# First unit of the up projection in a fused decoder layer: where its weight sums lie, when its weights are split, and where the norm's statistics stand

## The chip, the core and the metric

One core of a Trainium2 chip runs the whole kernel. The metric is the time of one execution on the device, in microseconds (us); the runs agree within some tenths of a per cent.

## What is computed

One decoder layer over 576 tokens (512 of a prompt and 64 of eight short sequences), width 1024. Three branches of token mixing are gated, summed and sent through `w_out`; then comes the part that this change touches:

```python
x = x + merged @ w_out
a, b = jnp.split(_rmsnorm(x, g_ffn) @ w_up, 2, axis=-1)   # w_up: 1024 x 5632
x = x + (jax.nn.silu(a) * b) @ w_down                      # w_down: 2816 x 1024
```

After it a final RMSNorm gives the output. All is float32, to float32's accuracy.

## The kernel before

**Products in three passes.** TensorE multiplies float32r, so each operand is split into a high part (ScalarE copies to float32r) and a low part (VectorE subtracts). A product is hi times hi, hi times lo and lo times hi. Weights arrive as panels of 128x1024, two buffers in turn (`w_raw`, `w_hi`, `w_lo`); `split_hi` (ACT, L730) and `split_lo` (DVE, L1240) prepare a panel while TensorE works on the one before. SyncE (SP) issues the loads in an order written out by hand; `load_w` waits until the buffer's former panel was split.

**w_out** is eight panels n = 0 to 7 of 48 matmuls each. After each panel DVE adds the result to the residual (L1696, which also frees the accumulator), and ACT and DVE make from it what the next stage needs: the tile times the norm's gain (L1135), seven combinations of tiles with high and low parts (L1139 to L1150 on ACT, L1701 to L1721 on DVE), and the squares' sum for the norm (L1123, L1277). Tiles are taken in such an order that two panels, n = 2k and 2k + 1, give one k of the up projection.

**The up projection** has 22 units; the first has the number `QK`. A unit multiplies two panels of `w_up` in seven products (j = 0 to 6) of 12 matmuls of 288 columns: a scheme of the Strassen-Winograd kind, which takes seven products of half panels where plain multiplication takes eight. Products 1 to 4 take sums and differences of half panels: `pair_s(1..4)`. For the first unit POOL makes these four (`first_sums`, L1895), for later ones DVE (`pair_sums`, L1375). `hi_of` (ACT, L836) and `lo_of` (DVE, L1394) split the seven operands; `first_lows` (L1400) gathers the first unit's on DVE: part 0 is j = 0, 1, part 1 is j = 2, 3, 4, part 2 is j = 5, 6. Sums 3 and 4 of every unit lie in `w_sum`, which has the bytes of `w_lo`, so the first unit's can't be written until w_out's last panels but one is multiplied (L1903).

The seven products share three accumulator banks, so ACT copies products 0, 1 and 2 out (`product_copy`, L846): product 2 on TensorE waits for copy 0, product 3 for copy 1, product 4 for copy 2 (L2176), and product 6 for two additions of DVE (L1746, L1751). Products 0 and 1 wait until w_out's last two accumulators are free, and k = 3 of each first product waits for the last tiles (`X_READY`).

**The norm's statistics.** The per-token scale is not needed before the first unit's results: TensorE sums the squares over the channels (`norm_stats`, L2058, ten matmuls of one column), DVE adds epsilon (L1249), POOL takes the power (L1829), DVE makes diagonal matrices (L1253), TensorE spreads them (`norm_bcast`, L2072), and ACT copies them out (`rms_out`, L750). Each engine runs its own list in order. On the first unit these lists are:

```python
PE:  product 0, 1, norm_stats, 2, 3, norm_bcast, 4, 5, 6           # L2491
DVE: first_lows(QK, 2), norm_stats, then up_unit(QK): lo_of(0, QK+1), pair_sums(1, QK+1), ...
ACT: hi_of(5), hi_of(6), then up_unit(QK): copy 0, hi_of(0, QK+1), copy 1, hi_of(1, QK+1), copy 2, ...
```

`hi_of(1, QK+1)` waits for `pair_sums(1, QK+1)`, and DVE's `norm_stats` for TensorE's and for POOL's power.

**down** has 24 panels. Its second panel is split by ACT (L1190) and DVE (L1772) at the end of the last up unit, ahead of the tiles `g_hi_tile`, `g_lo_tile` (k = 3 to 21) which the first down panel takes one by one.

Of the kernel before, what the change touches and what calls it, by code (L numbers as in the profile page):

```python
# [30 lines left out]
KT = D // P  # L31
# [28 lines left out]
FIRST = {}  # L60
# [12 lines left out]
QK = FIRST_PAIR["up"]  # L73
STREAM_AT = {"qk": FIRST["v"], "up": FIRST["down"], "down": FIRST["down"] + 2 * QK + 2 * FT}

NJ = 7
KH = KT // 2
KW = KH * P
# [29 lines left out]
def decoder_layer(nc, xT, memT, w_stream, page_table, cache_k, cache_v, mem_k, mem_v, consts,  # L108
# [3 lines left out]
    with ctx:  # L112
# [162 lines left out]
        def early_unit(i):  # L275

            return isinstance(i, int) and i < QK

        def pair_bank(j, i, s):

            a = 1 if early_unit(i) and i >= SWAP else 0
            return {"x": acc[a][:, s, 0:HT], "z": acc[1 - a][:, 0, 0:HT], "w": acc[1 - a][:, 1, 0:HT]}[BANK_OF[j]]
# [15 lines left out]
            return pair_at(j, i, w_lo, w_lo_q, w_lo_b)  # L298

        def pair_s(j, i):  # L300
            return w_sum[:, j - 3, :] if j >= 3 else (w_sum_q if early_unit(i) else w_sum_b)[:, j, :]

        def pair_part(j, i, s):
# [235 lines left out]
        def _(sp):  # L539
# [5 lines left out]
            def stream(start, end, off=2 * QK):  # L545
                with sp.Fori(start // 2, end // 2) as i:
                    for u in range(2):
                        load_w(2 * i + u, u, off)
# [151 lines left out]
            for c in range(4):  # L700
# [1 line left out]
                load_w(FIRST["mx_proj"] + 3 + 2 * c, 1)  # L702
                sp.wait_ge(acc_free[1], FIRST["mx_proj"] // 2 + c + 1)
                load_x(c, x_loaded[c])
            stream(FIRST["w_out"] + 2, FIRST["w_out"] + 6)
            sp.wait_ge(o_lo_done, 4 * KT)
            load_pair(QK, 1, STREAM_AT["up"])
            stream(FIRST["w_out"] + 6, FIRST["down"])
            sp.wait_ge(w_lo_done, FIRST["down"])
            load_pair(QK + 1, 0, STREAM_AT["up"])  # L710
            with sp.Fori(QK // 2 + 1, UNITS // 2) as i:
# [17 lines left out]
        def _(act):  # L729
            def split_hi(p, u):  # L730
                act.wait_ge(w_loaded[u], 16 * (p // 2 + 1) if isinstance(p, int) else 8 * (p - u) + 16)
                wait(act, mm_done, p - 1)
                nc.scalar.activation(w_hi[:, u, :], w_raw[:, u, :], ACT.Copy).then_inc(w_hi_done, 1)  # L733
# [112 lines left out]
            def product_copy(c, i, s, scale=1.0):  # L846

                j = (0, 1, 2)[c]
                act.wait_ge(pair_mm, NJ * i + j + 1)
                if not isinstance(i, int) or i >= 1:  # L850
                    act.wait_ge(pair_out, 4 * (i - 1) + (3, 2, 1)[c])
                if c == 2:
                    out = square[:, 0:HT]
                else:
                    out = gate[:, c * HT:(c + 1) * HT] if early_unit(i) else cp[:, c, :]
                nc.scalar.activation(out, pair_bank(j, i, s), ACT.Copy, scale=scale).then_inc(pair_copied, 1)

            for n in range(KT):
# [267 lines left out]
            for n in range(KT):  # L1126
                tile, u, k = W_OUT_TILE[n], n % 2, n // 2
                p = FIRST["w_out"] + n
                if n < KT - 2:
                    act.wait_ge(mm_done, p + 1)  # L1130
                    split_hi(p + 2, u)
                act.wait_ge(acc_free[u], FIRST["w_out"] // 2 + n // 2 + 1)
                if k >= 1:
                    act.wait_ge(x_lo, XH + 4 * (k - 1) + (2 if u == 0 else 4))
                nc.scalar.activation(scaled[:, u, :], x_sb[:, tile, :], ACT.Copy,  # L1135
                                     scale=par[:, G_FFN + tile:G_FFN + tile + 1]).then_inc(x_gained, 1)
                if u == 0:
                    act.wait_ge(x_gained, n + 1)
                    nc.scalar.activation(xs_hi[:, k, 0, :], scaled[:, 0, 0:HT], ACT.Copy)  # L1139
                    act.wait_ge(x_diff, XD + 4 * k + 1)  # L1140
                    nc.scalar.activation(xs_hi[:, k, 1, :], xs_raw[:, k, 1, :], ACT.Copy).then_inc(x_hi, 1)
                    resid_square(n, u, 2, tile)
                else:
                    act.wait_ge(x_gained, n + 1)
                    nc.scalar.activation(xs_hi[:, k, 3, :], scaled[:, 1, HT:T], ACT.Copy)
                    act.wait_ge(x_diff, XD + 4 * k + 3)
                    nc.scalar.activation(xs_hi[:, k, 4, :], xs_raw[:, k, 4, :], ACT.Copy).then_inc(x_hi, 1)
                    act.wait_ge(x_diff, XD + 4 * k + 4)
                    nc.scalar.activation(xs_hi[:, k, 5:7, :], xs_raw[:, k, 5:7, :], ACT.Copy).then_inc(x_hi, 1)
                    nc.scalar.activation(xs_hi[:, k, 2, :], scaled[:, 1, 0:HT], ACT.Copy).then_inc(x_hi, 1)  # L1150
                    resid_square(n, u, 2, tile)
                if n == KT - 3:
                    for j in (0, 1, 2):
                        hi_of(j, QK, 1)
                if n == KT - 2:
                    act.wait_ge(mm_done, FIRST["down"] - 1)
                    for j in (3, 4):
                        hi_of(j, QK, 1)
# [4 lines left out]
            def up_unit(i, s, first=False, last=False):  # L1163
                product_copy(0, i, s)
                if not last:
                    hi_of(0, i + 1, 1 - s)
                product_copy(1, i, s)
                if not last:
                    hi_of(1, i + 1, 1 - s)
                product_copy(2, i, s)  # L1170
                if not last:
                    hi_of(2, i + 1, 1 - s)
                    hi_of(3, i + 1, 1 - s)
                else:
                    act.wait_ge(pair_mm, NJ * i + 5)
                    split_hi(FIRST["down"], 0)
                if first:
                    rms_out(2, T)
                if not last:
                    hi_of(4, i + 1, 1 - s)  # L1180
                    hi_of(5, i + 1, 1 - s)
                act.wait_ge(ffn_ar, i - QK + 1)
                if not first:
                    act.wait_ge(pair_out, 4 * i)
                nc.scalar.activation(gate[:, :], scaled[:, 0, :], ACT.Silu).then_inc(ffn_silu, 1)
                if not last:
                    hi_of(6, i + 1, 1 - s)
                else:
                    act.wait_ge(pair_mm, NJ * i + 7)
                    split_hi(FIRST["down"] + 1, 1)  # L1190

            def g_hi_tile(k):
                act.wait_ge(pair_out, 4 * (QK + k + 1))
# [11 lines left out]
                g_hi_tile(k)  # L1205
            up_unit(UNITS - 1, 0, last=True)
            for k in range(G_LATE, FT):
                if k == 13:
                    act.wait_ge(mm_done, FIRST["down"] + 1)
                    split_hi(FIRST["down"] + 2, 0)  # L1210
                if k == 20:
                    act.wait_ge(mm_done, FIRST["down"] + 2)
                    split_hi(FIRST["down"] + 3, 1)
                g_hi_tile(k)
# [24 lines left out]
        def _(dve):  # L1239
# [448 lines left out]
            for n in range(KT):  # L1688
# [32 lines left out]
                    nc.vector.tensor_tensor(xs_lo[:, k, 2, :], b2[:, 0:HT], xs_hi[:, k, 2, :].bitcast(F32), ALU.subtract)\  # L1721
                        .then_inc(x_lo, 1)
                add_square(n, u, 2)
                if n >= KT - 3:
                    if n < KT - 1:
                        first_lows(QK, n - (KT - 3))
            first_lows(QK, 2)
            norm_stats(2, T)

# [3 lines left out]
            def up_unit(i, s, first=False, last=False):  # L1733
# [34 lines left out]
                nc.vector.tensor_tensor(g_tile[:, HT:T], gate[:, HT:T], b2, ALU.mult)  # L1768
                dve.wait_ge(pair_mm, NJ * i + 7)
                nc.vector.tensor_tensor(g_tile[:, 0:HT], gate[:, 0:HT], pair_bank(6, i, s), ALU.mult).then_inc(pair_out, 1)  # L1770
                if last:
                    split_lo(FIRST["down"] + 1, 1)  # L1772
                else:
                    lo_of(6, n, t)

            def g_lo_tile(k):
# [11 lines left out]
                g_lo_tile(k)  # L1788
            up_unit(UNITS - 1, 0, last=True)
            for k in range(G_LATE, FT):  # L1790
                if k == 13:
                    split_lo(FIRST["down"] + 2, 0)
                if k == 20:
                    split_lo(FIRST["down"] + 3, 1)
                g_lo_tile(k)
# [29 lines left out]
        def _(pool):  # L1825
# [69 lines left out]
            def first_sums(i, panels_end):  # L1895

                pool.wait_ge(pair_loaded[1], pair_here(i, 1))
                a11, a12, a21, a22 = (pair_raw(i, 1, n, k) for n in range(2) for k in range(2))
                for j, a, b, op in ((1, a21, a22, ALU.add), (2, pair_s(1, i), a11, ALU.subtract),
                                    (3, a12, pair_s(2, i), ALU.subtract), (4, a11, a21, ALU.subtract)):  # L1900
                    wait(pool, pair_sum, 4 * i + j - 1)
                    if j == 3:
                        pool.wait_ge(mm_done, panels_end - 1)  # L1903
                    nc.gpsimd.tensor_tensor(pair_s(j, i), a, b, op).then_inc(pair_sum, 1)

# [81 lines left out]
                nc.gpsimd.tensor_copy(q_mb[:, b % 2, :, 0:TS], zmT[:, :, SEQ + b * TS:SEQ + (b + 1) * TS]).then_inc(m_q, 1)  # L1987

            pool.wait_ge(mm_done, FIRST["w_out"])
            first_sums(QK, FIRST["down"])  # L1990

            norm_pow(2, T)
            norm_pow(3, T)
# [7 lines left out]
        def _(pe):  # L2001
# [489 lines left out]
            for j in range(NJ):  # L2491
                if j < 2:
                    pe.wait_ge(acc_free[j], FIRST["down"] // 2)
                product(j, QK, 1, first=True)
                if j == 1:
                    norm_stats(2, T)
                if j == 3:
                    norm_bcast(2, T)
            for j in range(NJ):
                product(j, QK + 1, 0)  # L2500
# [150 lines left out]
```

## Time and profile before

| what | value |
| --- | --- |
| median of 3 runs | 1336.87 us (1333.18 to 1337.77) |
| the profiled execution's own time | 1337.81 us |
| its span in the trace | 1335.9 us |
| TensorE busy with matmuls | 1307.6 us, 98% of the span |
| VectorE / ScalarE / GpSimd busy | 726.6 / 546.5 / 127.2 us |
| mean granted TensorE clock | 0.99 |

The span is one execution from its first to its last instruction; the execution's own time has 1.9 us more around it. A stretch where TensorE is idle is time that the kernel loses; the busy time of the others costs only where TensorE waits for it.

### The profile page before, as it was taken

How to read it: one execution, taken by the hardware profiler on the slowest of the kernel's cores; microseconds unless marked ns; L12 is line 12 of the kernel's file. 1: busy time of each engine (PE TensorE's matmuls, PEld its weight loads, DVE VectorE, ACT ScalarE, POOL GpSimd, SP SyncE). 2: the span in 40 equal slices, each digit the busy share in tenths (PEclk: the TensorE clock that was granted, in tenths of full speed). 3: DMA queues.
4: the chain of work that ended last, by engine and by line, in shares of the span. 5: the costliest groups of instructions: out<-in, count | busy, mean ns of one | idle time of the engine just before them, and what ended most of it. 6: DMA issues, size and time to landing. Idle time of an engine off the chain costs nothing.

```text
span 1335.9 us, 25775 instructions
## 1 busy us (share of the span) xinstructions
PE 1307.6 (98%) x9986; PEld 1237.1 (93%) x9986; DVE 726.6 (54%) x1271; ACT 546.5 (41%) x1062; POOL 127.2 (10%) x157
## 2 busy tenths in 40 slices
PE   8899999999999999999999999998999999999997
PEld 8889999999888888988988889997999999999997
DVE  6656785333566522322344333567888888863333
ACT  5443653113567722212322343255555555552220
POOL 3677000000010100000000000001000000000001
PEclk9999999999999999999999999998999999999998
DMA  6545223524122297857597122331222222122221
GB/s 233 167 151 189 96 95 112 160 93 148 58 90 75 90 294 240 268 191 254 198 332 289 42 64 81 115 128 63 96 94 93 93 90 94 60 89 93 81 94 71
DMA packets 82092, 179.16 MB, mean 134 GB/s; under 512 B 5869, under 2 KB 40941, under 8 KB 80982
## 3 DMA queue, kind: packets, MB, share of 16 engines
q1 hardware_dynamic: 77750, 158.31, 34.7%
q10 hardware_dynamic: 2496, 12.58, 2.7%
q0 software_dynamic: 1760, 7.08, 1.6%
q8 instruction: 59, 0.97, 0.3%
q14 instruction: 27, 0.22, 0.1%
HBM read 166.13 MB, written 14.18 MB: 135 GB/s over the span
## 4 chain that ended last, share of the span: by engine, by line
PE 62%; issue 31%; DVE 3%; POOL 2%; ACT 1%; DMA 1%; POOLq 0%; SPq 0%; ACTq 0%; DVEq 0%
PE acc L2012 42%; PE acc L2187 7%; PE ps L2267 2%; PE ps L2248 2%; PE ps L2324 1%; PE ps L2301 1%; PE ps L2432 1%; POOL ssum L1859 1%; PE ps L2448 1%; PE ps L2258 1%; PE ps L2399 1%; PE ps L2039 1%; PE ps L2209 1%; PE ps L2381 1%; DVE w_lo L1242 0%
## 5 line engine op out<-in xcount | busy, mean ns | idle before, releaser
L1242 DVE TENSOR_TENSOR w_lo<-w_raw,w_hi 128x1024 fp32r<-128x1024 f32 x128 | 160.9, 1257 | 298.5 <-ACT w_hi L733 298.0
L2012 PE MATMUL acc<-h_hi,w_hi 128*128 128x288 f32 x896 | 208.0, 314 | 2.5 <-POOL h_lo L1839 2.4
L733 ACT ACTIVATE w_hi<-w_raw 128x1024 fp32r<-128x1024 f32 x128 | 135.2, 1056 | 168.2 <-PE acc L2514 74.9
L2012 PE MATMUL acc<-h_lo,w_hi 128*128 128x288 f32 x896 | 193.0, 297 | 0.0
L2012 PE MATMUL acc<-h_hi,w_lo 128*128 128x288 f32 x896 | 192.8, 297 | 0.0
L2012 PEld LDWEIGHTS acc<-h_hi,w_hi 128*128 128x128 f32 x896 | 142.8, 190 | 13.8 <-issue 9.1
L2012 PEld LDWEIGHTS acc<-h_hi,w_lo 128*128 128x128 f32 x896 | 144.3, 189 | 0.0
L2012 PEld LDWEIGHTS acc<-h_lo,w_hi 128*128 128x128 f32 x896 | 144.2, 189 | 0.0
L2187 PE MATMUL acc<-xs_lo,w_hi 128*128 128x288 f32 x352 | 104.9, 298 | 0.0
L2187 PE MATMUL acc<-xs_hi,w_lo 128*128 128x288 f32 x352 | 104.8, 298 | 0.0
L2187 PE MATMUL acc<-xs_hi,w_hi 128*128 128x288 f32 x352 | 104.4, 297 | 0.0
L2187 PE MATMUL acc<-xs_hi,w_hi_b 128*128 128x288 f32 x264 | 78.9, 299 | 3.2 <-DVE x_sb L1696 2.5
L2187 PE MATMUL acc<-xs_lo,w_hi_b 128*128 128x288 f32 x264 | 78.6, 298 | 0.0
L2187 PE MATMUL acc<-xs_hi,w_lo_b 128*128 128x288 f32 x264 | 78.4, 297 | 0.0
L2514 PE MATMUL acc<-g_lo,w_hi 128*128 128x288 f32 x352 | 75.7, 296 | 0.0
L2012 PE MATMUL acc<-m_hi,w_hi 128*128 128x256 f32 (+1 forms) x256 | 66.2, 299 | 4.4 <-DVE w_lo L1242 4.0
L2514 PE MATMUL acc<-g_hi_main,w_hi 128*128 128x288 f32 x304 | 65.5, 297 | 1.5 <-DVE g_lo L1778 1.5
L2187 PEld LDWEIGHTS acc<-xs_hi,w_hi 128*128 128x128 f32 x352 | 66.7, 189 | 0.0
L2187 PEld LDWEIGHTS acc<-xs_lo,w_hi 128*128 128x128 f32 x352 | 66.7, 189 | 0.0
L2187 PEld LDWEIGHTS acc<-xs_hi,w_lo 128*128 128x128 f32 x352 | 66.4, 189 | 0.0
L844 ACT ACTIVATE w_hi<-w_sum 128x512 fp32r<-128x512 f32 x60 | 37.8, 632 | 67.6 <-DVE w_sum L1389 40.6
L2514 PE MATMUL acc<-g_hi_main,w_lo 128*128 128x288 f32 x304 | 65.4, 296 | 0.0
(388 smaller groups left out, 2929.0 us busy)
## 6 DMA issues: line engine op xcount, KB each, us to landing
w_raw<-w_stream SPq DMA_DIRECT2D x158, 512.0 KB, 3.6
v_pg<-cache_v SPq DMA_DIRECT2D x32, 512.0 KB, 4.7
w_raw_b<-w_stream SPq DMA_DIRECT2D x22, 512.0 KB, 4.2
k_even<-cache_k SPq DMA_DIRECT2D x16, 512.0 KB, 7.1
k_odd<-cache_k SPq DMA_DIRECT2D x16, 512.0 KB, 6.7
km_pg<-mem_k ACTq DMA_DIRECT2D x6, 1024.0 KB, 6.4
vm_pg<-mem_v ACTq DMA_DIRECT2D x6, 1024.0 KB, 6.8
x_sb<-xT SPq DMA_DIRECT2D x8, 576.0 KB, 5.9
```

Source lines behind the costliest of these rows:

```text
L733: nc.scalar.activation(w_hi[:, u, :], w_raw[:, u, :], ACT.Copy).then_inc(w_hi_done, 1)
L844: nc.scalar.activation(pair_hi(j, i), pair_part(j, i, s), ACT.Copy).then_inc(pair_hi_done, 1)
L1242: nc.vector.tensor_tensor(w_lo[:, u, :], w_raw[:, u, :], w_hi[:, u, :].bitcast(F32), ALU.subtract)\
L1859: nc.gpsimd.tensor_tensor(ssum[:, :], sq_slot[0] if k == 1 else ssum[:, :], sq_slot[k % 2], ALU.add)\
L2012: last = nc.tensor.matmul(acc[a][:, c, 0:n], w[:, u, k * P:(k + 1) * P], x[:, k0 + k, c * n:(c + 1) * n], start=start and k == 0 and t == ...
L2039: last = nc.tensor.transpose(bank(4 + u)[:, j * P:(j + 1) * P], turn[:, u, j * P:(j + 1) * P], ident)
L2187: last = nc.tensor.matmul(pair_bank(j, i, s), w[:, k * P:(k + 1) * P], x, start=BANK_START[j] and k == 0 and t == 0, stop=k == KH - 1 and ...
L2209: nc.tensor.matmul(bank(4 + u)[:, j * P:(j + 1) * P], s_nat[:, j, n * P:(n + 1) * P], sg_w[:, n, :], start=True, stop=True)
L2248: last = nc.tensor.matmul(bank(4 + c)[:, 0:w], qT[rows, h, i * P:(i + 1) * P], kT[rows, h, 0:w], start=True, stop=True)
L2258: last = nc.tensor.transpose(bank(6)[:, j * P:(j + 1) * P], a_p[:, m, j * P:(j + 1) * P], ident)
L2267: last = nc.tensor.matmul(bank(7)[:, i * DV:(i + 1) * DV], aT_p[:, m, j * P:(j + 1) * P], v_nat[:, j, h * DV:(h + 1) * DV], start=j == 0, ...
L2514: last = nc.tensor.matmul(acc[a][:, c, 0:HT], w[:, u, k * P:(k + 1) * P], x[:, c * HT:(c + 1) * HT], start=start and k == 0 and t == 0, st ...
```

## The change

Five edits. (1) `pair_s(3)` and `pair_s(4)` of the first unit move from `w_sum` to `cp` and `rms_b`, which are free then; POOL's wait before sum 3 goes, and ACT waits before copy 0 (which writes `cp`) until the low part of j = 3 is made. (2) SP loads the first unit's two panels after w_out's panels 2 and 3 instead of after its panels 2 to 5. (3) ACT's `hi_of(0..2)` and DVE's `first_lows(QK, 0)` move from w_out's tile n = 5 to n = 4. (4) On TensorE `norm_stats` moves from behind product 1 to behind product 3, `norm_bcast` from behind product 3 to behind product 5; DVE's `norm_stats` stays where it is. (5) down's second panel is split behind four tiles (k = 3 to 6) on ACT and DVE instead of ahead of them.

```diff
@@ pair_s
+            if isinstance(i, int) and i == QK and j >= 3:
+                return cp[:, :, :].rearrange("p a n -> p (a n)")[:, 0:KW] if j == 3 else rms_b[:, 0:KW]
             return w_sum[:, j - 3, :] if j >= 3 else (w_sum_q if early_unit(i) else w_sum_b)[:, j, :]
@@ sync
-            stream(FIRST["w_out"] + 2, FIRST["w_out"] + 6)
+            stream(FIRST["w_out"] + 2, FIRST["w_out"] + 4)
             sp.wait_ge(o_lo_done, 4 * KT)
             load_pair(QK, 1, STREAM_AT["up"])
-            stream(FIRST["w_out"] + 6, FIRST["down"])
+            stream(FIRST["w_out"] + 4, FIRST["down"])
@@ scalar, product_copy
+                if c == 0 and isinstance(i, int) and i == QK:
+                    act.wait_ge(pair_lo_done, NJ * QK + 4)
                 nc.scalar.activation(out, pair_bank(j, i, s), ACT.Copy, scale=scale).then_inc(pair_copied, 1)
@@ scalar, w_out
-                if n == KT - 3:
+                if n == KT - 4:
                     for j in (0, 1, 2):
                         hi_of(j, QK, 1)
@@ scalar, up_unit
                 if not last:
                     hi_of(6, i + 1, 1 - s)
-                else:
-                    act.wait_ge(pair_mm, NJ * i + 7)
-                    split_hi(FIRST["down"] + 1, 1)
@@ scalar, tiles of down
             for k in range(G_LATE, FT):
+                if k == G_LATE + 4:
+                    split_hi(FIRST["down"] + 1, 1)
@@ vector, w_out
-                if n >= KT - 3:
-                    if n < KT - 1:
-                        first_lows(QK, n - (KT - 3))
+                if n == KT - 4:
+                    first_lows(QK, 0)
+                if n == KT - 2:
+                    first_lows(QK, 1)
             first_lows(QK, 2)
             norm_stats(2, T)
@@ vector, up_unit
-                if last:
-                    split_lo(FIRST["down"] + 1, 1)
-                else:
+                if not last:
                     lo_of(6, n, t)
@@ vector, tiles of down
+                if k == G_LATE + 4:
+                    split_lo(FIRST["down"] + 1, 1)
@@ gpsimd, first_sums
-                    if j == 3:
+                    if j == 3 and panels_end:
                         pool.wait_ge(mm_done, panels_end - 1)
...
-            first_sums(QK, FIRST["down"])
+            first_sums(QK, 0)
@@ tensor
                 product(j, QK, 1, first=True)
-                if j == 1:
+                if j == 3:
                     norm_stats(2, T)
-                if j == 3:
+                if j == 5:
                     norm_bcast(2, T)
```

## Rows read from the trace of the kernel before

**Rows 1.** The page's busy times of the whole span, TensorE first

```profile
PE 1307.6 (98%) x9986; PEld 1237.1 (93%) x9986; DVE 726.6 (54%) x1271; ACT 546.5 (41%) x1062; POOL 127.2 (10%) x157
```

**Rows 2.** What TensorE waited for, 880 us to the end: total, times, longest

```profile
PE ps L2063 <- DVE ssum L1277: 2.8, 1, 2.8
PE acc L2187 <- DVE x_sb L1696: 2.5, 1, 2.5
PE acc L2514 <- DVE g_lo L1778: 1.5, 1, 1.5
PE acc L2187 <- DVE xs_lo L1704: 0.7, 1, 0.7
```

**Rows 3.** Timeline of TensorE, first up unit: start, us, instruction, idle before

```profile
915.58 0.30 PE L2187 MATMUL acc<-xs_hi,w_hi_b 128*128 128x288 f32 x1
...
920.82 0.40 PE L2187 MATMUL acc<-xs_hi,w_hi_b 128*128 128x288 f32 x1 [2.48 <-DVE x_sb L1696]
...
925.66 2.29 PE L2063 MATMUL ps<-cst,ssum 128*128 128x1 f32 x10 [2.76 <-DVE ssum L1277]
927.81 0.59 PE L2187 MATMUL acc<-xs_hi,w_hi_b 128*128 128x288 f32 x1
...
933.17 1.02 PE L2087 MATMUL ps<-diag,cst 128*128 128x512 f32 x2
...
934.17 0.38 PE L2187 MATMUL acc<-xs_hi,w_hi 128*128 128x288 f32 x1
...
939.07 0.29 PE L2187 MATMUL acc<-xs_hi,w_hi_b 128*128 128x288 f32 x1
```

**Rows 4.** Stretches (length, busy by engine, granted clock, DMA): first up unit

```profile
920.00:925.00 5.00, 2.08 (x12) 1.73 (x12) 4.07 (x10) 3.58 (x7) 0.00 (x0) 0.73 0.00 0
925.00:930.00 5.00, 4.34 (x19) 4.34 (x20) 2.52 (x7) 1.82 (x5) 1.19 (x1) 0.50 0.36 129
930.00:935.00 5.00, 5.00 (x27) 4.52 (x26) 4.64 (x10) 2.00 (x4) 0.00 (x0) 0.75 0.20 81
```

**Rows 5.** Stretches early in the kernel, behind a wait of 2.3 us

```profile
44.00:46.00 2.00, 2.00 (x15) 2.00 (x16) 0.57 (x2) 0.00 (x0) 2.00 (x3) 0.76 0.80 246
46.00:48.00 2.00, 2.00 (x11) 2.00 (x11) 1.14 (x2) 0.00 (x0) 2.00 (x3) 0.50 0.61 229
48.00:50.00 2.00, 2.00 (x17) 2.00 (x16) 1.72 (x5) 0.79 (x1) 1.69 (x3) 0.89 0.00 0
```

**Rows 6.** Timeline of VectorE, w_out and first up unit

```profile
886.50 0.75 DVE L1696 TENSOR_TENSOR x_sb<-acc,x_sb 128x576 f32<-128x576 f32 x1
...
911.26 1.85 DVE L1277 TENSOR_TENSOR ssum<-ssum,gate 128x576 f32<-128x576 f32 x1
...
914.23 0.74 DVE L1696 TENSOR_TENSOR x_sb<-acc,x_sb 128x576 f32<-128x576 f32 x1
...
920.01 0.75 DVE L1696 TENSOR_TENSOR x_sb<-acc,x_sb 128x576 f32<-128x576 f32 x1
...
929.45 1.07 DVE L1253 TENSOR_SCALAR diag<-cst,small 128x128 f32<-128x128 f32 x5 [1.30 <-POOL small L1829]
```

**Rows 7.** Timeline of ScalarE, first up unit

```profile
925.62 0.39 ACT L856 ACTIVATE cp<-acc 128x288 f32<-128x288 f32 x1
...
931.76 0.63 ACT L844 ACTIVATE w_hi_b<-w_sum_b 128x512 fp32r<-128x512 f32 x1 [4.94 <-DVE w_sum_b L1382]
932.30 0.39 ACT L856 ACTIVATE square<-acc 128x288 f32<-128x288 f32 x1
```

**Rows 8.** Timeline of GpSimd, w_out

```profile
886.42 1.32 POOL L1904 TENSOR_TENSOR w_sum_b<-w_raw_b 128x512 f32<-128x512 f32 x1 [177.98 <-issue]
...
909.49 1.52 POOL L1904 TENSOR_TENSOR w_sum<-w_raw_b,w_sum_b 128x512 f32<-128x512 f32 x1 [20.38 <-PE acc L2012]
```

**Rows 9.** Timeline of VectorE, start of down

```profile
1176.37 1.23 DVE L1242 TENSOR_TENSOR w_lo<-w_raw,w_hi 128x1024 fp32r<-128x1024 f32 x1
1177.51 6.77 DVE L1778 TENSOR_TENSOR g_lo<-g_sb,g_hi_main 128x576 fp32r<-128x576 f32 x10
```

## The prediction, made before the changed kernel ran

> **What bounds the kernel now.** I read the page's busy times first: TensorE is busy for 98% of the span [rows 1], so only its waits and its slow stretches can be won, and everything on the other engines counts only where TensorE waits for it. The list of its waits from w_out's end on is short: 2.8, 2.5 and 0.7 us around the first up unit, 1.5 us at the start of down [rows 2]. That is 7.5 us in all. The timeline of TensorE then shows where they lie [rows 3]: product 0 begins at 915.58, product 1 only at 920.82, behind the last tile's residual addition that frees its accumulator; the statistics at 925.66, behind the last squares; products 2 and 3 run from 927.81 to 933.17, the spreading follows, products 4 to 6 run from 934.17, and the next unit begins at 939.07. The stretches give the second price [rows 4]: the granted clock is 0.73, 0.50 and 0.75 of full over three times 5 us. With only two levels (2.4 and 1.2 GHz) that is 2.7 + 5.0 + 2.5 = 10.2 us at the lower one, and it began behind TensorE's idle stretches. From 934.17 to 939.07 three products take 4.90 us, so one takes 1.63 at the full clock; products 2 and 3 took 5.36 together, 2.1 more than that.
>
> **The change, part by part.** The sum is made against the profiled execution (1337.81 us, span 1335.9 and 1.9 around it); the median of the runs is 0.9 below.
>
> *Sums, early loads, early splits.* The last tiles are late because DVE is: before the residual addition at 914.23 it spent 1.85 us on an addition beside POOL's sum, where the addition at 914.23, of the same size, takes 0.74 [rows 6, 8], so 1.1 was lost there. The operation before it stood beside the other late sum, so I take the same again as an estimate. Then came two low parts in the 1.12 us from 913.11 to 914.23 [rows 6]. Together 3.3 us leave this place. What goes in: on tile n = 4, ACT's three high parts (0.63 each by the row of that shape [rows 7]) stand ahead of the split of w_out's last panel, and DVE's two low parts too. No row shows how much of these 1.9 us falls into waits that are there anyway, so the bounds are 0 and 1.9; I take the middle, 1.0. So DVE comes to the last two tiles 2.3 us earlier, if the early sums cost nothing.
>
> They do cost something. POOL's four sums now run as soon as the two loads land, some two panels earlier than the first sum at 886.42 [rows 8], and beside DVE's work on tiles 0 and 1. At up to 1.1 us each that is 0 to 4.4 us of delay for DVE, of which the slack of the following panels takes back a part. I take 0.4 us as left over at the last tile: a net **1.9 us earlier** (ends 0.9 and 2.3).
>
> The Trainium skill (SBUF — State Buffer, Who interferes with whom) says that a VectorE instruction with two SBUF inputs and a GpSimd one that reads SBUF exclude each other for the whole instruction. By that rule each of the four could block DVE for a whole sum, which speaks against moving them; the 1.85 us addition agrees. What that would do stands below as a rival.
>
> The rest of these edits costs nothing: SP's two loads are issued early, behind a wait that is long over, and the panels queued behind them wait for their buffers' splits anyway; if they landed late, w_out's panel 4 would be the first to notice. Copy 0 now waits for the low part of j = 3, which DVE makes before the last tile's addition, 5.6 us before copy 0 [rows 6, 7]; behind it on ACT stand all copies, so if that cover went, product 2 would wait.
>
> *Statistics two products later.* Product 1 can begin at 920.01 + 0.75 - 1.9 = 918.9, and ends at 920.5. Product 2 needs copy 0. ACT makes it behind its work for the last tile, at 925.62, 5.61 us after that tile's addition [rows 6, 7], and this chain is unchanged: copy 0 ends at 926.01 - 1.9 = **924.1**. So instead of waiting 2.76 us for squares TensorE waits 3.6 us for copy 0, and product 2 begins at 924.1 instead of 927.81: 3.7 us won.
>
> Now what the statistics had behind them. In the profile they end at 927.95, and copy 2 ends at 932.69 [rows 3, 7]: 4.74 us of DVE's epsilon, POOL's power, DVE's diagonals (till 930.52 [rows 6]), DVE's low part and sum for the next unit, ACT's high part of that sum, released by DVE L1382, then copy 2 [rows 7]. Copy 2 is not part of the norm, but stands on ACT behind `hi_of(1, QK+1)`, which waits for a sum that stands on DVE behind `norm_stats`. Before, products 2 and 3 (5.36 us) ran in these 4.74 us and hid them. Now products 2 and 3 come before the statistics, and product 4 needs copy 2: **nothing is left to hide them**. At the full clock, from the start of product 2 to the next unit: two products 3.27, statistics 1.15 (half of the 2.29 at the lower clock [rows 3]), wait 4.74, two products 3.27, spreading 1.00, product 6 1.63: 15.06 us. Before it was 939.07 - 927.81 = 11.26. So 3.8 us lost against 3.7 won: nothing, before the clock.
>
> *The clock.* TensorE now waits for 3.6 us before product 2 and 4.74 us before product 4, with one-column matmuls in front of the latter. An early wait of 2.3 us with the same statistics was followed by 0.96 + 2.0 + 0.44 = 3.4 us at the lower clock [rows 5]. Such a stretch costs half its length where there is work. I take one behind each wait: 2 x 1.7 = 3.4 us. Ends: 0, if the low stretches pass while TensorE waits, and 5.1, half of the 10.2 us above. The 11.26 has its own slow products in it, so this is all on top. The first unit ends 3.8 - 3.7 + 3.4 = **3.5 us later**.
>
> The spreading behind product 5 also brings the norm's scale later to the first results; the next unit's products 0 and 1 cover that, so nothing, at most 0.5 us.
>
> *Down.* DVE's first tile of the main group began at 1177.51, behind the split at 1176.37 of 1.23 us, which a later panel needs; TensorE waited 1.5 us for it [rows 2, 9]. With the split behind four tiles the first tile begins some 1.2 us earlier, and most of the 1.5 goes. But four tiles on, the split (1.23) stands before k = 7. DVE makes a tile in 0.68 us (6.77 for ten [rows 9]), TensorE takes one in six matmuls, half of a product's twelve: 0.82. Four tiles win 4 x 0.14 = 0.6 of the split's 1.23, and about 0.6 us of wait comes back at k = 7. I take **0.8 us won** (ends 0 and 1.5). The second panel itself begins only after k = 7, so its split is in time.
>
> **Sum:** 3.5 - 0.8 = 2.7 us slower: 1340.5 against the profiled execution's 1337.81, and 1339.6 against the median. That is 0.20%; a measurement of this kernel tells 0.3% (4.0 us) from no change.
>
> **The rivals.** *A, slower: POOL's early sums put DVE so far behind that TensorE stalls in w_out.* The place is DVE's addition for tile 2 (886.50, ended 887.25 [rows 6]), which frees the accumulator of panel 4. That panel begins four panels of 4 x 1.63 = 6.5 us before 915.58, at 889.5. So it decides from 2.2 us of delay on. By the exclusion, four sums of 1.32 to 1.52 us [rows 8] could block 5.6 us; TensorE would then stall for up to 3 us, and the last tiles would come no earlier: +0.5 to +3 in w_out and about 1 more at product 2 on top of 2.7, so 4 to 7 us slower, 1341 to 1344. For it: DVE is busy almost throughout these tiles. Against: POOL can be the one that waits, and the addition at 886.50, beside a sum, took its normal 0.75. Chance 0.2.
>
> *B, faster: the latency behind the statistics doesn't hold up product 4.* Then the 4.74 us and its low stretch (1.7) vanish from the sum: 2.7 - 6.4 = 3.7 us faster, or 5.4 with no low stretch at all: 1331 to 1333. It needs copy 2 before ACT's high part of the sum; the order in ACT's list speaks against it, and so does the row at 931.76, whose release is DVE's sum. Chance 0.07.
>
> *C, no change in effect: the statistics were moved but the clock is as before.* With nothing added for the clock the sum is 0.1 - 0.8: 0.7 us faster, 1336. Chance 0.13.
>
> **How the numbers follow.** My forecast has the remaining 0.6. Its own range comes from its ends: 1.9 earlier (0.9 to 2.3), clock 3.4 (about 2 to 5.1), down 0.8 (0 to 1.5): 0.2 to 6 us slower, 1337 to 1343. A third of it lies above 4.0 us. Slower by over 0.3%: 0.2 + most of A, 0.18: 0.38. Faster: most of B, 0.06. The rest, 0.56, within 0.3%. The range leaves out B and the top of A: 1335 to 1344. The predicted time is the forecast's, 1339.6.
>
> **What would show it.** Right: DVE's addition for the last tile about 2 us earlier; TensorE's waits no longer naming the squares, but ACT's copy 0 before product 2 (3 to 4 us) and ACT's copy 2 before product 4 (over 4 us, all of it behind DVE's `norm_stats`); two spells of the lower clock or one long one; POOL's four sums in one piece beside tiles 0 and 1, with DVE operations there of over 1 us; a wait of about 0.6 us at down's k = 7. Wrong: product 4 following the statistics at once, a wait in w_out of over 1 us, or down waiting for its second panel.

## The result, and the profile after

The changed kernel takes 1344.07 us (median of 6 runs, 1342.82 to 1345.13); the kernel before, run beside it, 1337.1. The ratio is 1.0059 (95% interval 1.0048 to 1.0070): **slower by some 7 us**. The forecast was 1339.6, in a range of 1335 to 1344. The mechanism that it named is in the trace, its main wait almost to the tenth of a us; two costs in its sum were taken too small.

The profiled execution of after took 1343.22 us (span 1341.3), 5.4 more than that of before. First the page's busy times and the list of TensorE's waits from w_out on (total, times, longest), which answer to [rows 1] and [rows 2]:

```profile
PE 1307.9 (98%) x9986; PEld 1236.5 (92%) x9986; DVE 725.8 (54%) x1271; ACT 545.8 (41%) x1062; POOL 126.7 (9%) x157
```

```profile
PE acc L2191 <- issue: 7.2, 2, 4.8
PE acc L2191 <- DVE x_sb L1699: 2.5, 1, 2.5
PE acc L2518 <- DVE g_lo L1780: 0.5, 2, 0.3
PE acc L2016 <- DVE x_sb L1699: 0.5, 1, 0.5
```

The wait for the squares is gone, as was meant. In its place stand two waits, 7.2 us in all, that the list puts down to "issue" because it finds no single releaser, and a new one inside w_out (L2016). The timeline of TensorE shows where they are (start, us, instruction, idle before; it answers to [rows 3], and its first line is w_out's first matmul):

```profile
863.28 0.43 PE L2016 MATMUL acc<-m_hi,w_hi 128*128 128x288 f32 x2
...
883.10 0.53 PE L2016 MATMUL acc<-m_hi,w_hi 128*128 128x288 f32 x2 [0.46 <-DVE x_sb L1699]
...
915.59 0.30 PE L2191 MATMUL acc<-xs_hi,w_hi_b 128*128 128x288 f32 x1
...
919.92 0.40 PE L2191 MATMUL acc<-xs_hi,w_hi_b 128*128 128x288 f32 x1 [2.48 <-DVE x_sb L1699]
...
925.21 0.58 PE L2191 MATMUL acc<-xs_hi,w_hi_b 128*128 128x288 f32 x1 [2.33 <-issue]
...
930.86 1.17 PE L2067 MATMUL ps<-cst,ssum 128*128 128x1 f32 x10
...
936.87 0.58 PE L2191 MATMUL acc<-xs_hi,w_hi 128*128 128x288 f32 x1 [4.83 <-issue]
...
941.89 1.02 PE L2091 MATMUL ps<-diag,cst 128*128 128x512 f32 x2
...
944.56 0.29 PE L2191 MATMUL acc<-xs_hi,w_hi_b 128*128 128x288 f32 x1
```

Executions differ by some us before w_out is reached (here 1.1), so I count from its first matmul, which in before stands at

```profile
864.38 0.30 PE L2012 MATMUL acc<-m_hi,w_hi 128*128 128x288 f32 x1
```

| stretch | before, us | after, us | difference | forecast |
| --- | --- | --- | --- | --- |
| w_out's first matmul to product 0 | 51.20 | 52.31 | +1.1 | 0 |
| product 0 to product 2 | 12.23 | 9.62 | -2.6 | -3.7 |
| product 2 to the next unit | 11.26 | 19.35 | +8.1 | +7.2 |
| together | 74.69 | 81.28 | **+6.6** | +3.5 |

The first row is not lost by itself. In both kernels product 1 waits 2.48 us for the last tile's addition, and product 2 for copy 0 behind it, so up to product 2 it is VectorE's and ScalarE's lists that count: product 2 comes 1.5 us earlier instead of 3.7.

The 4.83 us before product 4 are the heart of it. The timeline of ScalarE shows who held it up (it answers to [rows 7]):

```profile
924.72 0.39 ACT L860 ACTIVATE cp<-acc 128x288 f32<-128x288 f32 x1
...
935.84 0.63 ACT L846 ACTIVATE w_hi_b<-w_sum_b 128x512 fp32r<-128x512 f32 x1 [9.91 <-DVE w_sum_b L1385]
936.38 0.39 ACT L860 ACTIVATE square<-acc 128x288 f32<-128x288 f32 x1
```

ACT stood idle for 9.91 us before `hi_of(1, QK+1)`, for a sum of DVE; copy 2 (L860 into `square`) comes right behind it, and product 4 behind that. DVE in its turn sat in `norm_stats`, as its timeline shows:

```profile
932.07 0.16 DVE L1252 TENSOR_SCALAR small<-ps 128x5 f32<-128x5 f32 x1 [6.16 <-PE ps L2067]
933.53 1.07 DVE L1256 TENSOR_SCALAR diag<-cst,small 128x128 f32<-128x128 f32 x5 [1.30 <-POOL small L1833]
...
935.12 0.68 DVE L1385 TENSOR_TENSOR w_sum_b<-w_raw 128x512 f32<-128x512 f32 x1
```

From the statistics' end on TensorE (930.86 + 1.17) to copy 2's end (936.77) it is 4.74 us, the latency that the profile of before had shown.

The stretches show the clock around the waits (length, busy by engine, granted clock, DMA; they answer to [rows 4]):

```profile
920.00:925.00 5.00, 2.88 (x12) 2.53 (x12) 4.20 (x9) 4.39 (x9) 0.00 (x0) 0.53 0.00 0
925.00:930.00 5.00, 4.79 (x20) 4.82 (x21) 0.91 (x2) 0.93 (x3) 0.00 (x0) 0.50 0.56 197
930.00:935.00 5.00, 2.03 (x16) 1.95 (x14) 1.63 (x7) 0.00 (x0) 1.19 (x1) 0.84 0.03 13
935.00:940.00 5.00, 3.13 (x13) 3.16 (x14) 3.67 (x7) 2.09 (x4) 0.00 (x0) 0.50 0.00 0
940.00:945.00 5.00, 5.00 (x33) 4.52 (x32) 3.25 (x6) 1.87 (x5) 0.00 (x0) 0.92 0.01 3
```

There are two spells at the lower level. The first begins in product 1, behind its wait of 2.48 us, and lasts through the wait before product 2 until product 3 is nearly done; the second begins within the wait before product 4. Between them lies a spell at the full clock, of which the last two us fall into that wait, where they are of no use.

w_out's new wait comes from VectorE. POOL's first early sum, and DVE's work on tile 0 beside the four sums, with the same operations on tile 2 for comparison:

```profile
874.85 1.29 POOL L1908 TENSOR_TENSOR w_sum_b<-w_raw_b 128x512 f32<-128x512 f32 x1 [167.52 <-issue]
...
879.16 1.39 POOL L1908 TENSOR_TENSOR rms_b<-w_raw_b 128x512 f32<-128x512 f32 x1
```

```profile
874.95 1.50 DVE L1704 TENSOR_TENSOR xs_raw<-scaled 128x288 f32<-128x288 f32 x1 [0.84 <-ACT scaled L1139]
876.97 0.96 DVE L1706 TENSOR_TENSOR xs_lo<-scaled,xs_hi 128x288 fp32r<-128x288 f32 x1 [0.51 <-ACT xs_hi L1145]
877.85 1.55 DVE L1707 TENSOR_TENSOR xs_lo<-xs_raw,xs_hi 128x288 fp32r<-128x288 f32 x1
879.32 1.85 DVE L1280 TENSOR_TENSOR ssum<-ssum,square 128x576 f32<-128x576 f32 x1
...
882.22 0.74 DVE L1699 TENSOR_TENSOR x_sb<-acc,x_sb 128x576 f32<-128x576 f32 x1
...
890.60 0.46 DVE L1704 TENSOR_TENSOR xs_raw<-scaled 128x288 f32<-128x288 f32 x1 [0.84 <-ACT scaled L1139]
891.57 0.46 DVE L1706 TENSOR_TENSOR xs_lo<-scaled,xs_hi 128x288 fp32r<-128x288 f32 x1 [0.51 <-ACT xs_hi L1145]
891.95 0.45 DVE L1707 TENSOR_TENSOR xs_lo<-xs_raw,xs_hi 128x288 fp32r<-128x288 f32 x1
892.32 0.75 DVE L1280 TENSOR_TENSOR ssum<-ssum,square 128x576 f32<-128x576 f32 x1
...
919.12 0.75 DVE L1699 TENSOR_TENSOR x_sb<-acc,x_sb 128x576 f32<-128x576 f32 x1
```

One operation after the other is held up: 1.50, 0.96, 1.55 and 1.85 us where 0.46, 0.46, 0.45 and 0.75 are normal, 3.7 us in all. So the addition for tile 1 (882.22) freed its accumulator late, and TensorE's panel 3 waited for it at 883.10. In before that addition came 5.32 us behind the one for tile 0, here 8.86:

```profile
874.38 0.75 DVE L1696 TENSOR_TENSOR x_sb<-acc,x_sb 128x576 f32<-128x576 f32 x1
...
879.70 0.75 DVE L1696 TENSOR_TENSOR x_sb<-acc,x_sb 128x576 f32<-128x576 f32 x1
```

```profile
873.36 0.75 DVE L1699 TENSOR_TENSOR x_sb<-acc,x_sb 128x576 f32<-128x576 f32 x1
```

The additions for all eight tiles, in us behind w_out's first matmul:

| tile | 0 | 1 | 2 | 3 | 4 | 5 | 6 | 7 |
| --- | --- | --- | --- | --- | --- | --- | --- | --- |
| before | 10.00 | 15.32 | 22.12 | 28.22 | 35.01 | 40.92 | 49.85 | 55.63 |
| after | 10.08 | 18.94 | 25.73 | 30.96 | 37.75 | 44.54 | 50.05 | 55.84 |

From there VectorE goes from tile to tile without slack (idle time that a delay could fall into): the 3.6 us by which tile 1 is late are still there at tile 2. 0.9 us comes back on the way to tile 3, where two sums stood in before; 0.9 is lost again at tile 5 to the low parts that were moved there; 3.4 is won at tile 6, where the late sums stood. The last addition is 0.2 us later than before: all that was to be won there had been spent.

Part of this belongs to the one execution. Tile 0's addition stands behind a split that waits for the load of a panel, and comes 9.4 to 10.2 us behind w_out's start in the traced executions. In three kernels below with the same early sums (the move undone, copy 2's wait taken away, early copies) it came at 9.44 to 9.58; there w_out takes 51.7 to 51.8 us instead of 52.31, and the last addition stands at 55.2 to 55.3.

Down went as forecast. TensorE's two short waits there are in the list above (0.5 us in all, 1.5 in before); the longer one, 0.3 us, is the one at k = 7.

### The profile page after: what moved, and what is told of

It reads as the page before. It is cut to its first block, busy times and chain, and to the rows that moved or that the text cites. A ratio compares the mean times of both kernels' runs of the same rounds, so it can differ in the third digit from the quotient of the medians.

```text
span 1341.3 us, 25774 instructions
## 1 busy us (share of the span) xinstructions
PE 1307.9 (98%) x9986; PEld 1236.5 (92%) x9986; DVE 725.8 (54%) x1271; ACT 545.8 (41%) x1062; POOL 126.7 (9%) x157
## 4 chain that ended last, share of the span: by engine, by line
PE 59%; issue 31%; DVE 3%; DMA 2%; ACT 2%; POOL 1%; SPq 0%; POOLq 0%; ACTq 0%; DVEq 0%
PE acc L2016 39%; PE acc L2191 7%; PE ps L2271 2%; PE ps L2252 2%; DMA w_raw<-w_stream 2%; PE ps L2328 1%; PE ps L2305 1%; PE ps L2436 1%; PE ps L2452 1%; POOL ssum L1863 1%; ACT w_hi L735 1%; PE ps L2262 1%; DVE w_lo L1245 1%; PE ps L2403 1%; PE ps L2043 1%
## 5 line engine op out<-in xcount | busy, mean ns | idle before, releaser
L2016 PE MATMUL acc<-h_hi,w_hi 128*128 128x288 f32 x896 | 208.1, 314 | 2.4 <-POOL h_lo L1843 2.4
L2016 PE MATMUL acc<-h_lo,w_hi 128*128 128x288 f32 x896 | 192.9, 297 | 0.0
L2016 PE MATMUL acc<-h_hi,w_lo 128*128 128x288 f32 x896 | 192.6, 296 | 0.0
L2016 PEld LDWEIGHTS acc<-h_hi,w_hi 128*128 128x128 f32 x896 | 142.7, 190 | 13.8 <-issue 9.1
L2016 PEld LDWEIGHTS acc<-h_lo,w_hi 128*128 128x128 f32 x896 | 144.2, 189 | 0.0
L2016 PEld LDWEIGHTS acc<-h_hi,w_lo 128*128 128x128 f32 x896 | 144.0, 189 | 0.0
L2016 PE MATMUL acc<-m_hi,w_hi 128*128 128x256 f32 (+1 forms) x256 | 65.7, 297 | 6.4 <-DVE w_lo L1245 5.2
L2016 PE MATMUL acc<-m_lo,w_hi 128*128 128x256 f32 (+1 forms) x256 | 63.9, 290 | 0.0
```

The lines of the kernel that those rows point to most:

```text
L2016: last = nc.tensor.matmul(acc[a][:, c, 0:n], w[:, u, k * P:(k + 1) * P], x[:, k0 + k, c * n:(c + 1) * n], start=start and k == 0 and t == ...
```

## The experiments

Theory 1 is the prediction's: product 4 waits for copy 2, behind the norm, with nothing left to hide it, and the clock pays again. Theory 2 is its rival A: POOL's early sums put VectorE behind, and the statistics' new place is harmless. Eight kernels were run.

**Undo the move alone.** The changed kernel with TensorE's statistics where they were:

```diff
-                if j == 3:
+                if j == 1:
                     norm_stats(2, T)
-                if j == 5:
+                if j == 3:
                     norm_bcast(2, T)
```

> The changed kernel with the statistics and the spreading back behind products 1 and 3 (the other four edits stay). Theory 1 (the loss is product 4's wait for copy 2 with nothing left to hide the statistics' latency, and the clock behind it): the unit takes the form of before, only the tiles' squares and down differ; 0.1 us from w_out, 0.75 won in down, so about 0.6 us faster than before, 1336.5, ratio 0.9995. Theory 2 (the loss is POOL's early sums that put DVE behind): it stays slow, +5 to +7 us, 1342 to 1344.

Measured: 1335.33 us, ratio to before 0.9999 (0.9989 to 1.0009). The loss is gone. The other four edits together neither win nor lose anything that can be told.

**Make the move alone.** The kernel before with the same edit the other way round.

> The kernel before with only the statistics and the spreading moved two products later. Theory 1: product 2 starts with copy 0 at about 926.0 instead of 927.8 (1.8 us won), then from product 2 to the next unit 19.4 us as in the changed kernel instead of 11.3 (8.1 lost): +6.3 us, 1343.4, ratio 1.0047; the wait before product 4 is 4.8 us again. Theory 2: DVE and POOL are as before in w_out, so no loss: 0 to 1.8 us faster, 1335 to 1337.

Measured: 1343.39 us, ratio 1.0064 (1.0050 to 1.0078). The whole loss comes from this edit; POOL's sums and the loads are as in before here. TensorE's waits in this kernel's first unit, again 4.8 us without one releaser (the traced execution, 1339.88 us, was the fastest of the five; from product 2, at 923.25, to the next unit, at 941.92, it takes 18.7 us):

```profile
PE acc L2187 <- issue: 6.9, 2, 4.8
PE acc L2187 <- DVE x_sb L1696: 2.5, 1, 2.5
PE acc L2187 <- DVE xs_lo L1704: 0.7, 1, 0.7
```

These two settle it between the theories: the move brings the whole loss without the early sums, and the early sums bring none that can be told without the move. Theory 2 is not the cause of the loss, though its delay is in the trace.

**Take away what copy 2 waits for.** The changed kernel with the statistics late, as it has them, but DVE's part of them behind the next unit's first sums:

```diff
             first_lows(QK, 2)
-            norm_stats(2, T)
...
                     pair_sums(2, n, t)
                     lo_of(1, n, t)
+                if first:
+                    norm_stats(2, T)
```

> The changed kernel with DVE's part of the statistics moved behind the next unit's first low parts and sums (lo_of 0, pair_sums 1 and 2, lo_of 1), so that copy 2 no longer waits for the norm. Theory 1: product 4 follows the statistics at once; from product 2 to the next unit 10.3 us and some 1.7 for the clock instead of 19.4, so 7 us faster than the changed kernel and 0 to 2 us faster than before: 1335 to 1337. Theory 2: as the changed kernel, +5 to +7 us. Theory 3 (the clock alone, whatever waits): most of the loss stays, +3 to +5.

Measured: 1335.05 us, ratio 1.0002 (0.9991 to 1.0013). Product 4 now follows the statistics at once; the timeline of TensorE:

```profile
929.96 1.17 PE L2068 MATMUL ps<-cst,ssum 128*128 128x1 f32 x10
931.00 0.38 PE L2192 MATMUL acc<-xs_hi,w_hi 128*128 128x288 f32 x1
```

So it was the order in DVE's list, not the statistics' place on TensorE by itself, and theory 3, most of the loss by the clock alone, is out as well. It brings no gain over before, though: TensorE's list still has a wait of 3.1 us before product 2, for copy 0.

**The clock by itself.** The changed kernel with matmuls in TensorE's waits whose result nobody reads (12 behind product 0, 20 behind product 1, 30 behind the statistics):

```diff
+            def up_warm(n):
+                for _ in range(n):
+                    nc.tensor.matmul(bank(7)[:, 0:HT], xs_hi[:, 0, 0, 0:P], xs_hi[:, 0, 0, :], start=True, stop=True)
...
                 product(j, QK, 1, first=True)
+                up_warm({0: 12, 1: 20}.get(j, 0))
                 if j == 3:
                     norm_stats(2, T)
+                    up_warm(30)
```

> The changed kernel with matmuls whose result nobody reads in TensorE's three waits (12 behind product 0, 20 behind product 1, 30 behind the statistics), so that the lower clock is taken away and the waits stay. Theory 1 says that of the 8.1 us lost behind product 2 some 3.8 are the exposed wait and 4.3 the clock: from product 2 to the next unit 15.1 us instead of 19.4, and product 1 at the full clock, so 4 us faster than the changed kernel and 2 to 4 us slower than before: 1339 to 1341. Rival (the wait alone, the clock recovers by itself): as the changed kernel, 1343 to 1344.

Measured: 1338.0 us, ratio 1.0017 (1.0007 to 1.0027), against 1.0059 for the changed kernel: 0.42%, 5.6 us, though no useful operation was moved in any list. The stretches of its first unit:

```profile
920.00:925.00 5.00, 4.19 (x32) 3.98 (x32) 4.09 (x8) 4.09 (x9) 0.00 (x0) 1.00 0.00 0
925.00:930.00 5.00, 5.00 (x41) 5.00 (x41) 0.80 (x5) 0.00 (x0) 1.19 (x1) 1.00 0.57 213
930.00:935.00 5.00, 4.22 (x32) 4.02 (x31) 4.87 (x12) 2.09 (x4) 0.00 (x0) 1.00 0.00 0
```

The clock stays at 1.00 throughout. From product 2 to the next unit it takes 15.24 us here, by these two matmuls:

```profile
923.42 0.38 PE L2196 MATMUL acc<-xs_hi,w_hi_b 128*128 128x288 f32 x1 [0.81 <-issue]
...
938.66 0.29 PE L2196 MATMUL acc<-xs_hi,w_hi_b 128*128 128x288 f32 x1
```

The prediction's sum without the clock was 15.06. The changed kernel's 19.35 are thus 15.2 of work and wait and 4.1 of clock. The rest of the 5.6 us is not in this unit. Product 1 ran at the lower clock too, but that cost nothing, since copy 0 and not product 1 releases product 2: it begins 61.88 us behind w_out's first matmul here, which stands at

```profile
861.54 0.43 PE L2016 MATMUL acc<-m_hi,w_hi 128*128 128x288 f32 x2
```

and 61.93 behind it in the changed kernel. The intervals of the two ratios leave 3.6 to 7.6 us as a rough estimate, so 4.1 agrees with the runs.

**POOL's sums elsewhere.** The changed kernel with the loads of the first unit back behind panel 5:

```diff
-            stream(FIRST["w_out"] + 2, FIRST["w_out"] + 4)
+            stream(FIRST["w_out"] + 2, FIRST["w_out"] + 6)
...
-            stream(FIRST["w_out"] + 4, FIRST["down"])
+            stream(FIRST["w_out"] + 6, FIRST["down"])
```

> The changed kernel with the first unit's two loads back behind w_out's panel 5; POOL's four sums then run together beside tiles 2 and 3. Theory 2 in its part for w_out (the four early sums stop VectorE on tile 0 and TensorE on panel 3): w_out takes 51.2 us again instead of 52.3 and the last tile's addition comes up to 1.5 us earlier, so 1 to 2.5 us faster than the changed kernel: 1341.5 to 1343. Rival: the four sums cost DVE the same wherever they stand, and nothing changes: 1344.

Measured: 1341.91 us, ratio 1.0049 (1.0036 to 1.0062). Against the changed kernel's 1.0059 the intervals overlap, so the time doesn't settle it. The trace does for w_out: no wait of TensorE there, 51.20 us to product 0 again, and the last tile's addition 54.82 us behind w_out's start instead of 55.84. But the sums cost VectorE 2.7 us at their new place too, on three operations of tile 2 (3.7 on four of tile 0), two of which are

```profile
888.19 1.55 DVE L1707 TENSOR_TENSOR xs_lo<-xs_raw,xs_hi 128x288 fp32r<-128x288 f32 x1
...
889.66 1.84 DVE L1280 TENSOR_TENSOR ssum<-ssum,square 128x576 f32<-128x576 f32 x1
```

About half of the 1.0 us is the execution's: tile 0's addition stood at 9.51 us here and at 10.08 in the changed kernel's. Against the kernels with the same early sums and tile 0 at 9.44 to 9.58, whose last addition stands at 55.2 to 55.3, the late loads bring 0.4 to 0.5 us.

**Down alone.** The kernel before with only down's second split behind four tiles.

> The kernel before with only down's second split behind four tiles. The changed kernel's trace has 141.9 us from down's first matmul to its end where before has 142.6, so 0.75 us faster than before: 1336.3, ratio 0.9994. Rival: the win is given back at the end, no difference.

Measured: 1335.47 us, ratio 0.9996 (0.9985 to 1.0007). TensorE's wait there is 0.5 us in two pieces instead of 1.5; 0.75 us is below what the runs can tell.

**A version that beats both.** If product 4's wait was a matter of order, so is product 2's. ACT makes copy 0 before the last tile and copy 1 within it, copy 2 first in the unit; DVE makes epsilon, the next unit's low part 0 and sum 1, the diagonals, and then the two additions that product 6 waits for:

```diff
                     for j in (3, 4):
                         hi_of(j, QK, 1)
+                    product_copy(0, QK, 1)
...
+                    if n == KT - 1:
+                        product_copy(1, QK, 1)
                     resid_square(n, u, 2, tile)
...
+                if first:
+                    product_copy(2, i, s)
...
-            norm_stats(2, T)
+            stats_eps(2, T)
...
                     pair_sums(1, n, t)
+                if first:
+                    stats_diag(2, T)
```

> The changed kernel with all that stands ahead of product 4 taken out of its way: ACT makes copy 0 before the last tile, copy 1 within it, copy 2 first in the unit; DVE makes epsilon, the next unit's low part 0 and sum 1, the diagonals, then the two additions that product 6 waits for. Theory 1: products 2 and 3 follow product 1 but for the last tile, the statistics begin some 5 us earlier than in the changed kernel, and products 4 to 6 follow them: from w_out's first matmul to the second unit 69 to 72 us (74.7 before, 81.3 changed), so 3 to 6 us faster than before with down's 0.75: 1331 to 1334. Rival (the clock, or the spreading behind product 5, takes its place): 1335 to 1337.

Measured: 1332.88 us, ratio to before 0.9975 (0.9967 to 0.9984).

The same with the two loads back behind panel 5:

> The kernel with early copies and the two loads back behind panel 5. If the early sums cost w_out 1.1 us, this is 1 to 2 us faster than the kernel with early copies: 1329.5 to 1333. If they cost the same wherever they stand, no difference between the two.

Measured: 1332.72 us, ratio 0.9973 (0.9963 to 0.9982): no difference from the one before it that the runs can tell. Both are faster than both kernels, by 0.25% against before. The second one's waits of TensorE from w_out to the second unit:

```profile
PE acc L2214 <- DVE x_sb L1714: 2.5, 1, 2.5
PE acc L2214 <- ACT cp L860: 1.7, 1, 1.7
```

From w_out's first matmul to the next unit it takes 69.0 us (863.45 to 932.46), where before has 74.7 and the changed kernel 81.3; 1.7 of that is lost again in the next unit, whose copy 0 stands behind ACT's work on the first unit's results. How much each of the moves in this version wins was not measured apart.

## Why the prediction was wrong where it was

**Right: where the time goes.** Product 2 is released by copy 0, the statistics no longer wait for squares, and product 4 waits 4.83 us for copy 2 behind the norm (4.74 forecast). Moved alone, the statistics bring the loss; with DVE's list put right it goes. Rival B needed copy 2 ahead of the sum in ACT's list: it is not. C fell as well, since the clock did fall twice.

**Right: down.** 0.8 us forecast, and 1.0 us less wait in the trace, with 0.3 of the 0.6 that was to come back at k = 7. The runs can't tell so little.

**Wrong: "a net 1.9 us earlier" for the last tile.** The step that failed was the price of POOL's early sums, of which 0.4 us were to be left over at the last tile. The other terms of that step held: 3.4 us left the place of the late sums (3.3 forecast), and the moved low parts cost 0.9 (1.0). The early sums cost 3.7 us on four operations of tile 0, inside the bound of 4.4 that the prediction had given; but the slack of the following panels, which was to take a part back, was not there: VectorE had none between its tiles. Only 0.9 us came back, because two sums no longer stood beside tile 2, so some 2.7 were left over instead of 0.4. The last addition came 0.2 us later instead of 1.9 earlier.

TensorE's stall is rival A's mechanism, one tile earlier than it was placed. I measured the slack at tile 2, with the row that I had, and not at tile 1, where the delay falls first: there the addition ended at 880.45 in before, 3.1 us ahead of panel 3 (144 matmuls behind w_out's first, at 883.58), and the delay was 3.5. I also counted the addition at 886.50, normal beside a sum, against A. It says nothing on the others: it reads an accumulator, and the four operations that were held up read none. The Trainium skill's rule (SBUF — State Buffer, Who interferes with whom) agrees with the trace in kind, with 1.50, 0.96, 1.55 and 1.85 us beside sums of 1.29 to 1.39; of the 5.6 us that the prediction worked out by it, 3.7 were lost.

**Wrong in size: the clock.** Taken at 3.4 us, one stretch of 3.4 us behind each wait. Measured between product 2 and the next unit: 19.35 - 15.24 = 4.1 us, inside the ends (0 to 5.1). These two steps are nearly all of the difference between the forecast's +3.5 and the +6.6 of the first unit: 2.2 us up to product 2 and 0.9 behind it.

**Wrong: the case structure.** A stood as an alternative to the forecast, with a chance of 0.2. Its mechanism and the exposed wait are independent and came together, so the range, which cut off the top of A, ended at 1344.0 where the median is 1344.07. The experiments bear out that A's part doesn't decide the sign: without it (the move alone) the kernel is as slow.

## What to carry to other kernels

Before a step with a long latency is moved behind other work, ask what that work had been hiding: here products 2 and 3 covered 4.7 us of norm on three other engines, and moved ahead of it they covered nothing. An operation that has nothing to do with the moved step can wait for it all the same, because it stands behind it in another engine's list; follow each list to the next thing that the bound engine needs, and reorder that list with the move. A wait of TensorE can have a second price in the granted clock, here 4.1 us beside two waits of 7.2, and it can be measured by filling the waits with matmuls whose result nobody reads. And a delay on an engine that goes through its list without slack comes out whole at the end of the list, so look for idle time on that engine before you count on slack.

## What the runs showed of the hardware

In the changed kernel the granted clock went back to 1.00 at about 931 us, when products 2 and 3 had run for 5 us at the lower level, and fell to 0.50 again at about 934, two us into the wait: the full clock was there for the last matmuls of product 3 and the statistics, and gone when product 4 began. With 62 matmuls in the waits whose result nobody reads it stayed at 1.00 over the whole unit, which took 4.1 us less.

GpSimd's sums and VectorE's operations took turns: four sums of about 1.4 us, back to back, lengthened four operations by 1.0, 0.5, 1.1 and 1.1 us, and the sums themselves hardly (1.29 to 1.39). The residual addition at 886.50 in before, which reads an accumulator, took its normal 0.75 us beside a sum.
